# A fused transformer step: convolution tiles scheduled from a table of quarters, their mean and variance in another PSUM bank

**Profiler page.** The page is one execution under the profiler, slowest core; times in us unless marked ns, Lnnn a source line. Parts: engine busy times, 40 slices in busy tenths (PEclk is TensorE's granted clock), DMA queues, the critical chain, the costliest instruction groups (busy, mean ns, idle before and its releaser), DMA issues.

```text
span 2684.2 us, 47198 instructions
## 1 busy us (share of the span) xinstructions
PE 2599.6 (97%) x18858; PEld 2495.0 (93%) x18858; DVE 1476.2 (55%) x2051; ACT 906.7 (34%) x968; POOL 325.7 (12%) x541
## 2 busy tenths in 40 slices
PE   8999999999999999999887899999999999999998
PEld 7999999999999998887664799999999999999997
DVE  5555555555555544367778445555555555555654
ACT  5222323232323342344444433222232323232443
POOL 3000000000000120245755110000000000000222
PEclk9999999999999999999898999999999999999999
DMA  6444444444444459889999844444444444444442
GB/s 238 152 149 148 156 141 156 141 156 143 154 142 155 141 181 338 334 299 343 388 356 361 307 147 151 153 145 152 145 156 142 155 141 156 143 154 143 139 157 86
DMA packets 93544, 506.24 MB, mean 189 GB/s; under 512 B 10562, under 2 KB 10563, under 8 KB 53891
## 3 DMA queue, kind: packets, MB, share of 16 engines
q1 hardware_dynamic: 92306, 496.59, 52.5%
q0 software_dynamic: 1136, 8.32, 0.8%
HBM read 495.63 MB, written 9.23 MB: 188 GB/s over the span
## 4 chain that ended last, share of the span: by engine, by line
PE 88%; DMA 3%; ACT 2%; SPq 2%; issue 2%; DVE 1%; POOL 1%; POOLq 0%; DVEq 0%; ACTq 0%
PE bank L1683 26%; PE bank L1684 25%; PE bank L1685 25%; PE bank L1768 2%; PE bank L1770 2%; PE bank L1769 2%; PE bank L1857 1%; DMA raw<-k_pool 1%; PE bank L1818 1%; DMA raw<-v_pool 1%; POOL ssq L579 1%; SPq L486 1%; SPq L491 1%; ACT w_hi L709 1%; DMA raw<-slabs_ffn 0%
## 5 line engine op out<-in xcount | busy, mean ns | idle before, releaser
L1683 PE MATMUL bank<-x_hi,w_hi 128*128 128x320 f32 x3456 | 1071.1, 310 | 16.0 <-DVE x_lo L1126 10.4
L1684 PE MATMUL bank<-x_lo,w_hi 128*128 128x320 f32 x3456 | 1069.0, 309 | 0.0
L1685 PE MATMUL bank<-x_hi,w_lo 128*128 128x320 f32 x3456 | 1068.9, 309 | 0.0
L1109 DVE TENSOR_TENSOR w_lo<-raw,w_hi 128x2048 fp32r<-128x2048 f32 x301 | 689.3, 2290 | 300.2 <-ACT w_hi L709 281.0
L709 ACT CAST w_hi<-raw 128x2048 fp32r<-128x2048 f32 x286 | 544.4, 1903 | 796.4 <-PE bank L1685 794.5
L1683 PEld LDWEIGHTS bank<-x_hi,w_hi 128*128 128x128 f32 x3456 | 649.6, 188 | 19.1 <-issue 14.1
L1684 PEld LDWEIGHTS bank<-x_lo,w_hi 128*128 128x128 f32 x3456 | 649.7, 188 | 0.2
L1685 PEld LDWEIGHTS bank<-x_hi,w_lo 128*128 128x128 f32 x3456 | 649.6, 188 | 0.0
L1683 PE MATMUL bank<-mid_hi,w_hi 128*128 128x320 f32 x1408 | 435.3, 309 | 1.0 <-DVE w_lo L1109 1.0
L1685 PE MATMUL bank<-mid_hi,w_lo 128*128 128x320 f32 x1408 | 435.1, 309 | 0.0
L1684 PE MATMUL bank<-mid_lo,w_hi 128*128 128x320 f32 x1408 | 435.1, 309 | 0.0
(11 more groups left out here) (219 smaller groups left out, 1935.6 us busy)
## 6 DMA issues: line engine op xcount, KB each, us to landing
raw<-slabs_ffn SPq DMA_DIRECT2D x263, 1024.0 KB, 4.8
raw<-k_pool SPq DMA_DIRECT2D x128, 512.0 KB, 6.5
raw<-v_pool SPq DMA_DIRECT2D x128, 512.0 KB, 6.4
raw<-slabs_in SPq DMA_DIRECT2D x64, 512.0 KB, 7.3
raw<-slabs_ple SPq DMA_DIRECT2D x18, 1024.0 KB, 4.8
raw<-slabs_out SPq DMA_DIRECT2D x16, 1024.0 KB, 5.9
raw<-slabs_in SPq DMA_DIRECT2D x8, 1024.0 KB, 4.8
h<-x_t SPq DMA_DIRECT2D x4, 640.0 KB, 9.5
```

The lines of the kernel that those rows point to most:

```text
L1109: vt.tensor_tensor(w_lo[n % 2][:, :, :], raw[n % 4][:, :].rearrange("p (k n) -> p k n", n=P), w_hi[n % 2][:, :, :].bitcast(F32), ALU.subtr ...
L1683: mm(out, w_hi[w2][:, t, :], xh, start=start, stop=False)
L1684: mm(out, w_hi[w2][:, t, :], xl, start=False, stop=False)
L1685: return mm(out, w_lo[w2][:, t, :], xh, start=False, stop=stop)
```

**Old kernel.**

| | us |
|---|---|
| median of 3 runs | 2685.16 |
| lowest, highest | 2683.87, 2685.42 |
| the profiled execution, its own time | 2685.97 |
| its span in the profile | 2684.2 |

**Task.**

```python
h = h + 0.5 * swiglu(rms_norm(h, g_ffn1), w_ffn1_gate, w_ffn1_up, w_ffn1_down)
u = rms_norm(h, g_mix) @ w_in                  # q, k, v (8 heads), and 2 x 1024 conv columns
o_attn = attend(q, k, v, lam)                  # differential attention; new tokens also see cache_k, cache_v
...
def conformer_conv(c_in, conv_prev, w_dw, b_dw, g_cn, b_cn):
    a, g = jnp.split(c_in, 2, axis=-1)
    u = a * jax.nn.sigmoid(g)
    u_ext = jnp.concatenate([conv_prev.astype(u.dtype), u], axis=1)
    y = lax.conv_general_dilated(u_ext, w_dw[:, None, :].astype(u.dtype), ...) + b_dw     # 31 taps, depthwise
    y = jax.nn.silu(group_layer_norm(y, g_cn, b_cn))                                      # 8 groups of 128
    return y, u_ext[:, -(CONV_KERNEL - 1):]
...
h = h + jnp.concatenate([o_attn, o_conv], axis=-1) @ w_out
h = h + 0.5 * swiglu(rms_norm(h, g_ffn2), w_ffn2_gate, w_ffn2_up, w_ffn2_down)
h = h + (p[l] @ w_ple_proj) * sigmoid(rms_norm(h, g_ple) @ w_ple_gate)                    # then a last rms_norm
```

**Patch.** Fixed period out, tables in: the value slab of tile c goes to quarter `CONV_AT[c]`, the gate slab to the next, and the mean and variance to `CONV_AT[c] + 5`. The 31 taps are divided evenly over the quarters between. Value slabs of the attention move too (`V_AT`). The two statistics go to columns 128 to 447 of E_BANK, which the value slabs use until quarter 15, so a convolution slab no longer waits for the logarithm of an earlier tile, and `combine` does. The last tile has its mean in quarter 34 and its sigmoid in 35; only its swish stays behind the loop. Outputs of a batch are stored in the first quarter of the next and no longer in the second, and the new-token weighings of batches 0 and 1 both go to quarter 15.

```diff
@@ -65,9 +65,8 @@
...
-PERIOD = 3
 LAG = 2
-FIRST_CONV = GROUPS * LAG
+FIRST_VALUES = GROUPS * LAG
@@ -94,9 +93,25 @@
...
-def conv_step(t):
-
-    return divmod(t - FIRST_CONV, PERIOD)
+CONV_AT = (10, 13, 16, 18, 21, 23, 26, 29)
+MEAN_AT = tuple(t + 5 for t in CONV_AT)
+TAPS_AT = tuple(tuple(range(max(CONV_AT[c] + 2, MEAN_AT[c - 1] if c else 0), MEAN_AT[c])) for c in range(8))
+
+
+def tile_at(times, t):
+
+    return times.index(t) if t in times else None
+
+
+def taps_at(t):
+
+    for c, quarters in enumerate(TAPS_AT):
+        if t in quarters:
+            n, i = len(quarters), quarters.index(t)
+            first, end = TAPS * i // n, TAPS * (i + 1) // n
+            cuts = [first + (end - first) * k // 5 for k in (0, 2, 3, 5)]
+            return c, list(zip(cuts, cuts[1:])), i == n - 1
+    return None
...
@@ -107,15 +122,15 @@
...
-V_AT = {8: (0,), 9: (1,), 10: (2, 3), 11: (4,), 12: (5,), 13: (6, 7)}
+V_AT = {8: (0,), 9: (1,), 10: (2,), 11: (3,), 12: (4, 5), 13: (6,), 14: (7,)}
 
 
 def slabs_at(t):
 
     if t < 8:
         return (t,)
-    c, r = conv_step(t)
-    conv = (16 + 2 * c + r,) if c < 8 and r < 2 else ()
+    value, gate = tile_at(CONV_AT, t), tile_at(CONV_AT, t - 1)
+    conv = (16 + 2 * value,) if value is not None else (17 + 2 * gate,) if gate is not None else ()
     return conv + tuple(8 + j for j in V_AT.get(t, ()))
 
@@ -126,16 +141,7 @@
...
-    if t < 7:
-        return slabs_at(t + 1)
-    if t == 7:
-        return slabs_at(8)[:1]
-    if t in V_AT:
-        return slabs_at(t)[1:] + slabs_at(t + 1)[:1]
-    c, r = conv_step(t)
-    if r == 0 and c < 8:
-        return (17 + 2 * c,)
-    return (18 + 2 * c,) if r == 2 and c < 7 else ()
+    return slabs_at(t)[1:] + slabs_at(t + 1)[:1] if t >= 8 else slabs_at(t + 1)[:1]
@@ -313,6 +319,7 @@
...
+        STATS = E_BANK[:, 2 * N_KEYS:2 * N_KEYS + NTOK]
@@ -439,8 +446,8 @@
...
-        XO = {"conv_a": 1, "heads_a": 2, "conv_b": 3, "conv_c": 4, "sample_a": 5, "sample_b": 6}
-        FIRST_USE = {HEADS + 4: "conv_b", KD - 1: "conv_c", 0: "sample_b"}
+        XO = {"conv_a": 1, "heads_a": 2, "conv_b": 3, "sample_a": 4, "sample_b": 5}
+        FIRST_USE = {HEADS + 4: "conv_b", 0: "sample_b"}
...
-                nc.scalar.activation(rms[:, :], D_BANK[:, 0:NTOK], ACT.Ln, bias=eps[:, 1:2],
+                nc.scalar.activation(rms[:, :], STATS, ACT.Ln, bias=eps[:, 1:2],
...
-                c, r = conv_step(t)
+                value, gate, glued = (tile_at(CONV_AT, t - n) for n in range(3))
+                meant, scaled_c, swished = (tile_at(MEAN_AT, t - n) for n in range(3))
...
-                if r == 2 and 0 <= c - 1 < 7:
-                    conv_square(c - 1)
+                if meant is not None:
+                    conv_square(meant)
...
-                if r == 1:
+                if gate is not None or scaled_c is not None:
                     sigmoid_tables()
-                    if c < 8:
-                        glu_sigmoid(c)
-                    if 0 <= c - 2 < 7:
-                        conv_sigmoid(c - 2)
+                    if scaled_c is not None:
+                        conv_sigmoid(scaled_c)
+                    if gate is not None:
+                        glu_sigmoid(gate)
...
-                if r == 2 and 0 <= c - 1 < 7:
-                    conv_root(c - 1)
+                if meant is not None:
+                    conv_root(meant)
...
-                if t == 35:
-                    conv_upper(4, 7, "conv_b")
             b = NB - 1
             out_read(b - 1)
             copy_ET(b, 0)
             copy_ET(b, 1)
-            conv_square(7)
             copy_ET(b, "new")
-            conv_root(7)
+            conv_upper(4, 8, "conv_b")
             copy_ET(b, 2)
-            sigmoid_tables()
-            conv_sigmoid(7)
-            exp_tables()
             sample_square(0)
             slab_upper(0)
             copy_ET(b, 3)
-            conv_upper(7, 8, "conv_c")
...
-                vt.scalar_tensor_tensor(out=tmp[1][:, :], in0=D_BANK[:, 0:NTOK], scalar=-1.0 / P, in1=y_c[:, :],
+                vt.scalar_tensor_tensor(out=tmp[1][:, :], in0=STATS, scalar=-1.0 / P, in1=y_c[:, :],
...
-                c, r = conv_step(t)
+                value, gate, glued = (tile_at(CONV_AT, t - n) for n in range(3))
+                meant, scaled_c, swished = (tile_at(MEAN_AT, t - n) for n in range(3))
                 begun_head, turned_head, ended_head = head_at(t), head_at(t - 1), head_at(t - 2)
                 first = [2 * PROC_AT[k] + e for k in splits_at(t)[:1] for e in range(2)]
                 second = [2 * PROC_AT[k] + e for k in splits_at(t)[1:] for e in range(2)]
                 new_scores = q == GROUPS - 1 and it < NB
+                double = len(V_AT.get(t, ())) == 2
+                tapped_c, ranges, ends = taps_at(t) or (None, (), False)
+                if meant is not None:
+                    sample_added(meant)
                 if t - 1 in V_AT:
                     read_v(V_AT[t - 1][-1])
-                if r == 0 and 0 <= c - 2 < 7:
-                    conv_scale(c - 2)
+                if scaled_c is not None:
+                    conv_scale(scaled_c)
                 if head_at(t - 3) is not None:
                     head_scale(head_at(t - 3))
-                if r == 2:
-                    if 0 <= c - 1 < 7:
-                        sample_added(c - 1)
-                    if 0 <= c - 2 < 7:
-                        conv_swish(c - 2)
-                    if c < 8:
-                        glu(c)
+                if swished is not None:
+                    conv_swish(swished)
+                if glued is not None:
+                    glu(glued)
                 if first:
                     half_low(first[0])
                 if it < NB:
                     read_scores(it, q)
                 if q == 0 and b == 2:
                     out_store(0)
-                if q == 1 and b >= 2:
+                if q == 0 and b >= 2:
                     out_store(b - 1)
-                if r == 0 and 0 <= c - 1 < 8:
-                    taps(c - 1, 8, 13)
-                if r == 1 and 0 <= c - 1 < 8:
-                    taps(c - 1, 17, 21)
-                if r == 2 and 0 <= c - 1 < 7:
-                    conv_center(c - 1)
+                if meant is not None:
+                    conv_center(meant)
+                for n0, n1 in ranges[:1]:
+                    taps(tapped_c, n0, n1)
                 if turned_head is not None:
                     head_weights(turned_head)
                 if first:
                     half_low(first[1])
-                if r == 0:
-                    if 0 <= c - 1 < 8:
-                        taps(c - 1, 13, 15)
-                    if c < 8:
-                        read_value(c)
-                    for n in second[:1]:
-                        half_low(n)
-                    if new_scores:
-                        read_new(it)
-                        maxima(it)
-                    if 0 <= c - 1 < 8:
-                        taps(c - 1, 15, 17)
-                if r == 1:
-                    if 0 <= c - 1 < 8:
-                        taps(c - 1, 21, 27)
-                    if c < 8:
-                        read_gate(c)
-                    for n in second[:1]:
-                        half_low(n)
-                    if new_scores:
-                        read_new(it)
-                        maxima(it)
-                    if 0 <= c - 1 < 8:
-                        taps(c - 1, 27, TAPS)
-                        sample_rest(c - 1)
-                if r == 2:
-                    double = len(V_AT.get(t, ())) == 2
-                    if double:
-                        read_v(V_AT[t][0])
-                    if new_scores:
-                        read_new(it)
-                        maxima(it)
-                    if c < 8 and not double:
-                        taps(c, 0, 4)
-                    for n in second[:1]:
-                        half_low(n)
-                    if c < 8:
-                        taps(c, 0 if double else 4, 8)
+                for n0, n1 in ranges[1:2]:
+                    taps(tapped_c, n0, n1)
+                if value is not None:
+                    read_value(value)
+                if gate is not None:
+                    read_gate(gate)
+                if double:
+                    read_v(V_AT[t][0])
+                for n in second[:1]:
+                    half_low(n)
+                if new_scores:
+                    read_new(it)
+                    maxima(it)
+                for n0, n1 in ranges[2:]:
+                    taps(tapped_c, n0, n1)
+                if ends:
+                    sample_rest(tapped_c)
                 if begun_head is not None:
                     head_read(begun_head)
                 for n in second[1:]:
@@ -1583,18 +1563,13 @@
                     inverse_sums(b)
                 if t == 34:
                     conv_lower(0, 4, "conv_a")
```

(49 more changed lines are left out.)

**After the run.** Run time stayed within half a per cent, up by 0.33%.

| | median us | lowest to highest | ratio to before (95% interval) |
|---|---|---|---|
| before (7 runs) | 2685.52 | 2683.87 to 2693.02 | |
| after (7 runs) | 2694.94 | 2694.32 to 2700.85 | 1.0033 (1.0020 to 1.0046) |

The account below looks back on a forecast made before the run. Between first value pages and output projection, TensorE and the transfers were taken to share the load. Minus 2.6, minus 1, plus 1 gave about minus 3 us, one more gained for mixture: 2681 us, range 2667 to 2692.

Parts of the forecast that it names:

- the last tile's statistics in quarter 34: Behind the loop, the last tile's mean, variance and swish leave a stretch mostly waiting for value pages: minus 1 us taken.
- 1 us in all against it: Plus 1 us for VectorE's taps in 22 quarters, two more table-load pairs on ScalarE, and the last mean before a weighing.
- Evening out the slabs: In the loop, one double and one empty quarter, 31.2 us, become two singles, 28.6 us: minus 2.6 us.
- the one for a better mixture: One more us of gain, as an estimate, for a better mixture of pages and slabs.
- My other side: Crowded two-quarter tiles make VectorE late with slab halves, some 3 us in each of four quarters: 2694 us; slower given 0.18.
- The wait on the logarithm: Removing the slabs' wait for the logarithm is worth nothing, as no such wait stands out.

**Why the prediction was wrong.**

**Outcome.** I forecast 2681 us (2667 to 2692), about 4 us faster; it came out 2694.94 us against 2685.52, 9.4 us slower, a ratio of 1.0033.

**The main cause: the last tile's statistics in quarter 34.** Quarters are the steps of the loop, each of which weighs four value pages. The step of the prediction that failed is the price of moving mean, variance and sigmoid of the last convolution tile from behind the loop into quarters 34 and 35. I took the move as a gain of 1 us, because they would leave a stretch that waits for value pages (I wrote swish for sigmoid; the swish stays there), and set 1 us in all against it, for VectorE's taps, the table loads and the mean in front of a weighing. Moved in the unchanged kernel with nothing else, that part made it 1.0030 (1.0020 to 1.0039) of its time, 8 us slower; taken back in the changed kernel, it left 1.0005 (0.9994 to 1.0015). The term was about plus 8 us where I had a net of nothing.

**How it costs.** Behind the loop the statistics stood among weighings of the last batch at a point where their inputs were ready: the mean waited for nothing. In quarter 34 they stand ahead of the weighing of that quarter, while VectorE ends the last rest taps (the taps of the new tokens) only at 1473.55 us. TensorE stood 5.90 us before the mean, with the weighing behind it, whose copied scores were there from 1469.8 us on. In quarter 35 the sigmoid with its two table loads, 3.2 us, stands on ScalarE before the read-out that the following combination and transposes wait for, and that step took 7.2 us in place of 4.95. The weighings of quarters 34 to 36 and the last of all start 9.5 to 11.7 us later, of which 4.3 us were there when quarter 34 began; the ring buffers come free later, and the last eight page transfers are issued from 1490.3 us in place of 1477.8. From quarter 34 to the output projection the transfers moved 326 GB/s, and 411 with the tile put back; 316 in the old kernel with only this part moved, and 367 without. I had the rows for it: the rest taps ended at 1466.6 us, in the very quarter to which the mean moved. I priced the stretch as slack of the transfers and not by asking when the buffers for the last pages come free.

**There are two holds, and taking one gave little.** With 15 of 31 taps left out on VectorE the wait before the mean was 0.48 us, and the changed kernel was still 8.65 us above the old one with the same taps left out. With only the sigmoid later the ratio was 1.0042, with only the mean behind the weighing 1.0047: no gain, and in the latter ScalarE stood 5.73 us for the same taps. With half the taps and the sigmoid later together it was 1.0003, as with half the taps and the tile put back. But the old kernel with half its taps has 0.9983, so that pair of edits took the gap from 3.9 to 2.0 thousandths and not to nothing, by 1.9; by medians it took 1.1. That two holds share the loss is what these runs suggest; how the loss divides between them is not shown. The stretch from quarter 34 to the output projection shows it in single executions: 28.5 us before, 36.8 after, 32.4 with half the taps, 33.5 with the sigmoid later, 29.7 with both. That is less than the times differ, so it is not the whole account of these runs.

The Trainium skill, page "ScalarE: Activation LUTs", section "What ACT_TABLE_LOAD costs", puts a switch at 1283 ns of load and about 1380 ns of drain. The trace agrees on the load, 1.28 us, but has the next instruction right behind it (1481.68, then 1482.97), so here the pair cost 2.6 us and not the 5.3 us that would come of the page's figures (an estimate).

**Evening out the slabs: right in kind, worth less.** I took 2.6 us for one double and one empty quarter made into two singles. The quarters with two slabs did go at about 20 us, and by the copy of quarter 14 the changed kernel was 8.8 us ahead, having done two slabs less, but at quarter 20, with as many slabs done in both, it was 0.2 us ahead. The first two singles, quarters 8 and 9, took 31.9 us (copies at 1089.8 and 1121.7 us), and 29.4 to 32.3 in the six other profiled executions with these places, where my estimate had 28.6: that came from 367 GB/s, a rate of later quarters; the whole stretch around them moved 333 GB/s. In the end no gain is left: with the last tile put back the ratio is 1.0005 (0.9994 to 1.0015), where this term and the one for a better mixture had nearly 4 us.

**VectorE in the crowded quarters.** My other side had 2694 us, by 3 us in each of the four quarters of tiles whose taps have only two. The time was nearly right, and by luck, as the mechanism was not what made it: the last tile's place alone made 8 us. In the changed kernel quarters 20 to 34 took 4.4 us more, but with the last tile put back 2.7, and other executions of the same places lie from 0.3 to 8.3 more than that of before, so these stretches are not settled by single traces. By the ratios, places, tap ranges, bank and the smaller moves together cost 0.5 thousandths with all taps (interval minus 0.6 to plus 1.5) and 2.0 with half of them (about 0.5 to 3.5, an estimate from the two intervals). Which of them it is stays open; fewer taps didn't make the cost smaller, which speaks against VectorE.

**The wait on the logarithm** that left the slabs' way I had put at nothing. No run tests it alone; with the last tile put back it is among the parts that together show no gain.

**What to carry to other kernels.**

Work moved out of a tail that waits for transfers is not free: where engines take their work in order, it may stand ahead of the instruction that frees the last transfers' buffers. Before moving a chain of dependent steps, write down for each engine which instruction stands directly behind each step, and compare the time at which the step's input is ready with the time at which that instruction now starts. And where a wait is made by two queues, test both together: moving one step on one of them gave nothing here, while shorter taps and the later sigmoid together came to the same ratio as the whole chain put back.

**What I had not expected.**

- With 15 of 31 taps left out on VectorE its busy time between 1226 and 1447 us fell from 167.0 to 126.6 us, and the kernel before gained only 1.7 thousandths, 4.6 us: VectorE, busy 76% of that stretch, set little of the kernel's time.
- TensorE's granted clock was 0.58 from 1500 to 1506 us (a mixture of 1.2 and 2.4 GHz), where the kernel before had 1.00 from 1490 to 1494, at its last weighing, and a weighing of 16 matmuls took 1.94 us against 1.07. Over the 36 us from 1494 us on it was 0.91 against 1.00. The stand before the mean is not shown to be the cause: with the last tile put back, where there was no such stand, the clock was 0.50 from 1488 to 1494 us and the last weighings took 1.93 us too.
